# Prefix projections ahead of their norm factor, FFN scratch filled DRAM to DRAM, and the sample tokens in a 160-column tile

## What was changed

The prefix projects `x * gamma` without its norm factor. The factor, one number a token, is multiplied in where the products leave PSUM (`pre_k`, `pre_v`, `pre_z`), and the contribution of the shift is computed once as a bias (four products of the shift with the weights, in two bf16 parts). The channel sums of the next tile stand ahead of the gate maxima in VectorE's order. The first adaLN pieces are loaded in the order 2, 3, 0, 1, with 3 buffers for them instead of 4.

The scratch is filled by DMAs from DRAM to DRAM with a cast, issued by GpSimd during the prefix; nothing of it passes through SBUF.

The FFN has 9 passes instead of 8 plus the sample's: pass 0 holds block 1 and the sample (160 columns) and runs in blocks 3 to 5 with slabs read from the scratch into 5 slots; pass 1 holds the other three blocks of tile 0 (384 columns) and runs in blocks 6 to 9; the other seven are as before.

```diff
+TA = 128 + TS
-        early = lambda k: 1 <= k <= 5
+        LE = 3
+        early = lambda k: 1 <= k <= LE
...
+        MO = [2, 3, 0, 1, 4, 5, 6, 7, 8, 9, 10, 11]
...
+        NF = NMT + 1
+        FL = [("up", s) for s in range(32)] + [("dn", s) for s in range(32)]
+        def cols_of(f):
+            return TA if f == 0 else 384 if f == 1 else 512
+        slot_a = [uT[:, 10:18, :], uT[:, 18:26, :], fs[0][:, :, :], fs[1][:, :, :], h2T[1][:, :, :]]
+        def slab_of(f, i):
+            return slot_a[i % 5] if f == 0 else fs[i % 2][:, :, :]
...
         def ffn_upto(k, x, pos):
-            if 2 <= k <= 5:
-                n = 4 * (k - 2) + (x >= 9) + (x >= 11) + (x >= 12) + (x >= 14)
...
+            if 3 <= k <= 5:
+                f, n = 0, max(0, x - 8) if k == 3 else 8 + 56 * (16 * (k - 4) + x) // 32
+            else:
+                f, q = divmod(k - 2, 4)
...
# TensorE, in ffn
-                            i = e.matmul(pb, lhsT=fs[q % 2][:, kc, ...], rhs=h2T[u % 2][:, kc, :], ...)
+                            m = e.matmul(pb[:, 0:N], lhsT=slab_of(f, i)[:, kc, ...], rhs=h2_of(f)[:, kc, :], ...)
# TensorE, before the blocks
+            def bias(key, n, w, ncols):
+                pb = ring((key,), "d_bias", n + 2)
+                for part in range(2):
+                    for kc in range(KC):
+                        i = e.matmul(pb[:, 0:ncols], lhsT=shb[:, part, kc:kc + 1].to_broadcast([128, 128]), rhs=w(kc), ...)
+                i.then_inc(S("p_bias"), 1)
...
-            mod(0)
-            n1p(0)
-            mod(1)
-            n1p(1)
-            mod(2)
-            mod(3)
+            mod(2)
+            n1p(0)
+            mod(3)
+            for b in range(4):
+                pkv(0, b, C_K, "pk", "d_kp4", "p_kp4")
+            mod(0)
+            mod(1)
+            e.wait_ge(S("d_bias"), 2)
+            bias("bk", 1, lambda kc: win[:, kc, C_K:C_K + 512], 512)
# ScalarE: gamma pass straight from x
-                    i = act(hTp[t % 2][:, c, :], hTp[t % 2][:, c, :], AF.Identity, scale=gam[:, 0, 0, c:c + 1], bias=modT[:, c, 0:1])
+                    i = act(hTp[t % 2][:, c, :], xr[t % 2][:, c, :], AF.Identity, scale=gam[:, 0, 0, c:c + 1])
# VectorE: factor at the eviction
-                tt(hTp[t % 2][:, :, b * 128:(b + 1) * 128], px(t, b), rsp[t % 2][...].unsqueeze(1).to_broadcast([128, KC, 128]), ALU.mult, "d_hp")
+                stt(Kp4[b], bank(place[("pk", t, b)]), rst[t % 2][:, b:b + 1], bkr, ALU.mult, ALU.add, "d_kp4")
# GpSimd
+            def keep_slab(i):
...
+                for h in range(4):
+                    e.dma_start(out=dst[:, 2 * h:2 * h + 2, :], in_=src[:, 2 * h:2 * h + 2, :]).then_inc(S("st_w%d" % (i // 2)), 16)
...
+            load_wa(8)
+            keep_slab(0)
+            load_wa(9)
+            keep_slab(1)
+            keep_slab(2)
+            load_wa(10)
+            keep_slab(3)
+            load_wa(11)
+            for i in range(4, 16):
+                keep_slab(i)
-            def load_sl(q):
...
-            def store_sl(q):
...
# the DMA queue of x tiles and slabs
+            e.wait_ge(S("ld_wk"), 16)
             e.dma_start(out=xr[1][:], in_=xp_d[1]).then_inc(S("ld_xr1"), 16)
+                if f == 0:
+                    e.wait_ge(S("st_w%d" % (i // 2)), 128)
+                    if i < 2:
+                        e.wait_ge(S("p_pkv"), 1)
+                        e.wait_ge(S("p_stp"), NPT)
+                    elif i < 4:
+                        e.wait_ge(S("p_mod"), 8 + i)
+                    elif i == 4:
+                        e.wait_ge(S("d_rp"), 4 * NPT)
```

More of the change, by code:

```diff
@@ L283, in n1p @@
                 e.wait_ge(S("d_rp"), 4 * t + 4)
-                e.matmul(ring(("n1p", t), "a_rsp", 2 * t + 1), lhsT=ones_f[:, :], rhs=rsp[t % 2], start=True, stop=True).then_inc(S("p_np"), 1)
+                pb = ring(("n1p", t), "a_rsp", 2 * t + 1)
+                for b in range(4):
+                    i = e.matmul(pb[:, b:b + 1], lhsT=rsp[t % 2][:, b * 128:(b + 1) * 128], rhs=ones_f[:, 0:1], start=True, stop=True)
+                i.then_inc(S("p_np"), 1)
+            def bias(key, n, w, ncols):
+                pb = ring((key,), "d_bias", n + 2)
+                for part in range(2):
+                    for kc in range(KC):
+                        i = e.matmul(pb[:, 0:ncols], lhsT=shb[:, part, kc:kc + 1].to_broadcast([128, 128]), rhs=w(kc), start=(part == 0 and kc == 0), stop=(part == 1 and kc == KC - 1))
+                i.then_inc(S("p_bias"), 1)
             def pz(t):
                 e.wait_ge(S("a_hgp"), t + 1)
+                if t == 0:
+                    e.wait_ge(S("d_gam"), 2)
                 pb = ring(("z", t), "d_gtp", 11 * t + 1)
@@ L491, in ffn @@
[L491 to L501, removed]
+                            m = e.matmul(pb[:, 0:N], lhsT=slab_of(f, i)[:, kc, (s % 4) * 128:(s % 4 + 1) * 128], rhs=h2_of(f)[:, kc, :], start=(kc == 0), stop=(kc == KC - 1))
@@ L511, in ffn @@
                         for j in range(8 * g, 8 * g + 8):
-                            i = e.matmul(pb, lhsT=w[:, j, :], rhs=uT[:, j, :], start=(j == 0), stop=(j == 31))
+                            m = e.matmul(pb[:, 0:N], lhsT=w[:, j, :], rhs=u_of(f)[:, j, :], start=(j == 0), stop=(j == 31))
                         if g == 3:
[L514 to L524, removed]
+                            m.then_inc(S("p_dn"), 1)
@@ L541, in tensor_program @@
+            bias("bk", 1, lambda kc: win[:, kc, C_K:C_K + 512], 512)
+            e.wait_ge(S("d_wg"), 1)
+            bias("bz", 2, lambda kc: wg[:, kc, :], 8)
+            pz(0)
+            pgates_a(0)
+            for b in range(4):
+                pkv(0, b, C_V, "pv4", "d_vp", "p_vp")
+                if b == 0:
+                    pgates_b(0)
+                if b == 1:
+                    pgates_c(0)
+            for t in range(1, NPT):
                 pz(t)
-                if t > 0:
-                    pstate(t - 1)
+                n1p(t)
+                pstate(t - 1)
@@ L544, in tensor_program @@
                 for b in range(4):
[L545 to L551, removed]
+                    pkv(t, b, C_K, "pk", "d_kp4", "p_kp4")
                     if b == 1:
@@ new lines, in scalar_program @@
+            for t in range(NPT):
+                nxt = t + 1 < NPT
+                pre_rs(t)
+                if t == 0:
+                    for b in range(4):
+                        pre_sq(1, b)
+                    pre_g(0)
+                    pre_x(1, 0, KC)
+                    pre_e(0)
+                    continue
+                if nxt:
+                    pre_x(t + 1, 0, 2)
+                pre_g(t)
+                if nxt:
+                    pre_x(t + 1, 2, KC)
+                    pre_sq(t + 1, 0)
+                    pre_sq(t + 1, 1)
+                    pre_sq(t + 1, 2)
+                else:
@@ L930, in scalar_program @@
-                if late and nxt:
-                    pre_pass(t + 1, 0, KC)
-                if nxt2:
-                    for b in range(0 if t == 0 else 3 if late else 2, 4):
-                        pre_sq(t + 2, b)
+                pre_e(t)
+                if nxt:
+                    pre_sq(t + 1, 3)
+                if t == 2:
+                    e.wait_ge(S("ld_ck"), 32)
+                    act(knb[:, :, :, :], knf[:, :].rearrange("p (k d) -> p k d", d=64).unsqueeze(2).to_broadcast([128, 2, 2, 64]), AF.Copy, "a_ckb")
@@ new lines, in ffn @@
+                        pb = bank(place[("dn", f, c)])
+                        if f == 0:
+                            stt(xrs[:, c, :], pb[:, 128:TA], modT[:, 40 + c, 1:2], xrs[:, c, :], ALU.mult, ALU.add)
+                        w0, w1 = ((0, 128), (128, 512), (0, 512))[min(f, 2)]
+                        xv = xr[xt_of(f) % 2][:, c, w0:w1]
+                        if f == NF - 1 and c == KC - 1:
+                            for w in range(0, 512, 256):
+                                stt(xv[:, w:w + 256], pb[:, w:w + 256], modT[:, 40 + c, 0:1], xv[:, w:w + 256], ALU.mult, ALU.add, "d_y")
+                            continue
@@ new lines, in vector_program @@
+            mod_add(2)
+            mod_add(3)
+            e.wait_ge(S("d_mod"), 2)
+            gammas(0, gn1T, 8)
+            e.wait_ge(S("d_gam"), 1)
+            for c in range(4, KC):
+                ts(hTp[0][:, c, :], xr[0][:, c, :], gam[:, 0, 0, c:c + 1], ALU.mult, "d_gam" if c == KC - 1 else None)
+            mod_add(0)
+            mod_add(1)
+            e.wait_ge(S("d_mod"), 4)
+            cp(shb[:, 0, :], modT[:, 0:8, 0], "d_bias")
+            e.wait_ge(S("d_bias"), 1)
+            tt(shb[:, 1, :], modT[:, 0:8, 0], shb[:, 0, :], ALU.subtract, "d_bias")
@@ new lines, in vector_program @@
+            pre_r(1, 0)
+            pre_r(1, 1)
+            e.wait_ge(S("p_bias"), 1)
+            cp(bkr, bank(place[("bk",)]), "d_bias")
+            pre_r(1, 2)
+            pre_r(1, 3)
+            e.wait_ge(S("p_bias"), 2)
```

(54 more changed lines are left out.)

445 lines of the change are left out of this document (181 added, 264 removed).

## The computation

```python
def trunk_layer(x, c, mixers, ...):
    sh1, sc1, ga1, sh2, sc2, ga2 = ada_modulation(c, w_ada, b_ada, x.dtype)   # silu(c) @ w_ada
    h = rmsnorm(x, g_norm1) * (1 + sc1) + sh1
    z = h @ w_in                  # mLSTM q|k|v|o-gate|i|f, attention q|k|v: 2824 columns
    ...
    h_m, attn, state = mixers(mq, mk, mv, log_i, log_f, aq, ak, av, sinks)
    ...
    x = x + ga1 * mix             # mix = concat(h_m, attn) @ w_out
    h2 = rmsnorm(x, g_norm2) * (1 + sc2) + sh2
    u = jnp.square(jax.nn.relu(h2 @ w_up))      # 1024 -> 4096
    x = x + ga2 * (u @ w_down)                  # 4096 -> 1024
    return x, state
# mixers: mLSTM in chunks with a carried state (C, n, m), and banded attention.
# x_prompt: 4 sequences of 8192 tokens; x_sample: 8 sequences of 32 tokens, with cached state.
```

## The kernel as it stood

| | value |
|---|---|
| median of 3 runs | 1791.57 us |
| profiled execution, its own time | 1791.25 us |
| its span (slowest core) | 1789.6 us |
| spans of the 8 cores | 1779.2 to 1789.6 us |
| TensorE busy | 1652.3 us, 92% |
| VectorE busy | 1003.3 us, 56% |
| ScalarE busy | 812.5 us, 45% |
| mean DMA rate | 145 GB/s |

### Its profile

How to read it: one execution, slowest core, us unless ns; L and a number is a source line. 1 busy time by engine, 2 the same in 40 slices (tenths; PEclk the granted TensorE clock), 3 DMA queues, 4 the chain that set the end, 5 groups by cost and what they waited for, 6 DMA issues and landing times.

```text
span 1789.6 us, 38538 instructions; the slowest of 8 cores (1779.2 to 1789.6 us)
## 1 busy us (share of the span) xinstructions
PE 1652.3 (92%) x13468; PEld 976.2 (55%) x13670; DVE 1003.3 (56%) x2755; ACT 812.5 (45%) x1532; POOL 91.9 (5%) x172
## 2 busy tenths in 40 slices
PE   1689977886999999999999999999999999999999
PEld 0345545674555555555555555555555555555444
DVE  4267656775655565556555655566556556654321
ACT  4577534663543454335434553455345533542120
POOL 2120011100000000000000000000000000000100
PEclk9999987998999999999999999999999999999999
DMA  9899868897234533452245224532452235224644
GB/s 194 182 201 220 188 102 226 155 209 229 107 113 131 174 107 106 130 179 105 91 131 184 97 103 130 177 107 107 130 177 107 107 130 166 95 95 122 193 149 159
DMA packets 50202, 260.10 MB, mean 145 GB/s; under 512 B 5728, under 2 KB 9984, under 8 KB 26336
## 3 DMA queue, kind: packets, MB, share of 16 engines
q1 hardware_dynamic: 26448, 173.71, 29.5%
q0 software_dynamic: 22848, 82.74, 20.8%
q10 hardware_dynamic: 720, 1.18, 0.2%
HBM read 260.99 MB, written 34.48 MB: 165 GB/s over the span
## 4 chain that ended last, share of the span: by engine, by line
PE 76%; DMA 10%; ACT 6%; issue 4%; DVE 3%; POOL 0%; DVEq 0%; ACTq 0%; POOLq 0%; SPq 0%
PE psp L512 24%; PE psp L490 20%; PE psp L249 13%; PE psp L341 6%; PE psp L474 6%; ACT sb_uT L679 3%; DMA sb_h2T<-w_ada 2%; DMA wdn_s<-sb_uT 2%; ACT sb_PmA L679 2%; DMA sb_uT<-w_down 1%; DMA wup_s<-sb_fs 1%; PE psp L454 1%; PE psp L442 1%; DMA sb_fs<-wup_s 1%; DMA sb_xr<-xp 1%
## 5 line engine op out<-in xcount | busy, mean ns | idle before, releaser
L490 PE MATMUL psp<-sb_h2T,sb_fs 128*128 128x512 bf16 x1973 | 459.3, 379 | 6.0 <-issue 2.1
L512 PE MATMUL psp<-sb_uT,sb_fs 128*128 128x512 bf16 x1975 | 459.0, 379 | 5.9 <-issue 2.2
L512 PEld LDWEIGHTS psp<-sb_uT,sb_fs 128*128 128x128 bf16 x2048 | 192.6, 98 | 206.4 <-issue 5.0
L490 PEld LDWEIGHTS psp<-sb_h2T,sb_fs 128*128 128x128 bf16 x2048 | 192.3, 98 | 205.4 <-issue 5.5
L679 ACT ACTIVATE sb_uT<-psp 128x512 bf16<-128x512 f32 (+1 forms) x294 | 177.1, 602 | 237.2 <-PE psp L490 217.2
L1069 DVE SCALAR_TENSOR_TENSOR sb_xr<-psp,sb_modT,sb_xr 128x128 f32<-128x128 f32 (+1 forms) x321 | 120.1, 424 | 271.3 <-PE psp L474 130.6
L249 PE MATMUL psp<-sb_win,sb_hT 128*128 128x512 bf16 (+3 forms) x1018 | 227.9, 363 | 9.0 <-ACT sb_PmA L679 5.3
L1059 DVE TENSOR_TENSOR sb_uT<-sb_uT 128x512 bf16<-128x512 bf16 x256 | 108.2, 423 | 180.2 <-ACT sb_uT L679 178.1
L249 PEld LDWEIGHTS psp<-sb_win,sb_hT 128*128 128x128 bf16 (+1 forms) x1056 | 104.0, 100 | 114.4 <-issue 24.1
L679 ACT ACTIVATE sb_sq<-sb_xr 128x1024 f32<-128x1024 f32 x44 | 90.9, 2066 | 109.1 <-DVE sb_rs L1079 82.7
L341 PE MATMUL psp<-sb_hT,sb_win 128*128 128x128 bf16 (+1 forms) x2112 | 125.8, 218 | 3.4 <-DVE sb_GA L1059 3.4
(11 more groups left out here) (231 smaller groups left out, 1826.0 us busy)
## 6 DMA issues: line engine op xcount, KB each, us to landing
sb_fs<-wup_s SPq DMA_DIRECT2D x64, 1024.0 KB, 5.8
sb_fs<-wdn_s SPq DMA_DIRECT2D x64, 1024.0 KB, 6.6
sb_xr<-xp SPq DMA_DIRECT2D x8, 2048.0 KB, 14.1
sb_xb<-xmb SPq DMA_DIRECT2D x32, 512.0 KB, 9.1
ym<-sb_xr POOLq DMA_DIRECT2D x56, 256.0 KB, 5.8
sb_xr<-xm POOLq DMA_DIRECT2D x12, 1024.0 KB, 8.2
sb_fs<-w_ada POOLq DMA_DIRECT2D x24, 256.0 KB, 21.0
sb_h2T<-w_ada POOLq DMA_DIRECT2D x24, 256.0 KB, 27.9
```

Of the source, the lines that this page charges most:

```text
L490: i = e.matmul(pb, lhsT=fs[q % 2][:, kc, (s % 4) * 128:(s % 4 + 1) * 128], rhs=h2T[u % 2][:, kc, :], start=(kc == 0), stop=(kc == KC - 1))
L512: i = e.matmul(pb, lhsT=w[:, j, :], rhs=uT[:, j, :], start=(j == 0), stop=(j == 31))
```

## On the chip

Run time went up by 0.52%.

The changed kernel takes 1803.13 us (median of 6 runs, 1796.84 to 1837.44) against 1792.12 us before, measured beside it: ratio 1.0052, 95% interval 1.0034 to 1.0069. It is slower by half a per cent, a small loss that the interval keeps clear of zero, where 1742 us, a gain of 50 us, was predicted. One of the six executions (1837.44 us) was disturbed, with a lower clock on half of the cores, and is left out of the ratio.

A forecast was written before the change was run, and what follows sets the result against it. From about 450 us TensorE alone was taken to hold the kernel, busy 394.3 of 400 us. 1791.6 - 30 (first full tile) - 15 (prefix) - 5 (early blocks) = 1741.6, say 1742 us; range 1715 to 1775.

The forecast's parts named there:

- The prefix becomes 15 us shorter: At the prefix's start, products no longer wait for the norm's serial chain (99.72 to 131.92 us): 15 us expected.
- The blocks ahead of block 6 gain 5 us, and pass 0's extra 21 us of TensorE work are paid out of its idle time: Early blocks, 250 to 450 us: some 5 us gained after 21 us of added work fill TensorE's 41 us idle.
- The 13.4 us of slab waits that were to be gained: Early blocks: the chain runs through slab traffic and TensorE waits 13.4 us for it; only some 5 us counted.
- The first full tile loses a quarter of its columns, 30 us: TensorE-bound part from about 450 us: first full tile has 384 columns instead of 512, so 30 us leave it.
- The bytes stay about the same: DMA traffic: a store is saved and a reload of all slabs added, so bytes stay about the same.
- The other side that was named: Scratch copies take DMA engines from x loads and adaLN weights; prefix and early blocks end 50 us later; 1797 us; slower 0.11.

## Looking back

### Why the prediction was wrong

The changed kernel took 1803.13 us, 1.0052 times the kernel before (1.0034 to 1.0069); 50 us less were forecast. The main cause, and the one that decides the sign, is one wait at the end of the prefix. The last adaLN piece, which is not wanted before the second gate, is multiplied by TensorE at the end of prefix tile 7, ahead of block 0. In the change it is issued at 211.78 us (175.90 before) and lands 41.50 us later, so TensorE stands idle for 16.44 us and block 0 starts 17.6 us later than before. With only the last two of these products moved into block 0, block 0 started at 255.4 instead of 272.4 us and the kernel took 1786.89 us, 0.9971 times the kernel before (0.9959 to 0.9982). A second loss of about the same size, 18.3 us, lies in blocks 3 to 5; its size is measured, its cause only in part. Set against the forecast, the end of a core is 61 us off: 32.6 us in the prefix, 23.1 in the blocks ahead of block 6 and 5.7 behind.

Step by step:

**"The prefix becomes 15 us shorter": wrong.** Tile 7 started 7.2 us earlier (211.3 instead of 218.5 us, median of the cores), half of the 15. The k products of tile 0, which no longer wait for the norm, did start 26 us earlier, but the tile's gate products started 9.3 us later (68.7 instead of 59.4 us): they now stand behind the fourth adaLN piece, used at 56.52 us, and the products of the bias, which were in no term of the forecast. The forecast also did not follow what the end of the prefix waits for. With three buffers instead of four for the adaLN pieces the last load is issued 36 us later, and it then stands behind the copies of four of the 16 slabs into the scratch. The copies behind it are not to blame: with those 12 left out the piece was used at 251.6 instead of 253.4 us, and with them held back at 250.0. The four ahead are: with all copies behind it, and the issue no earlier, it was used at 234.7 us and block 0 started at 252.3 us. The Trainium skill, "DMA: Bandwidth & Descriptors", section "Two DMAs through the same engine are not ordered", says that within one queue of one DMA engine the descriptors start in order. The runs agree with that order: 18.7 us came from the four ahead, 1.8 to 3.4 us from the twelve behind. What a fourth buffer, and with it an earlier issue, would have done with the four copies ahead was not tried.

Even with the wait gone the prefix is not shorter than before (255.4 against 254.8 us): the 7 us that tile 7 is ahead are lost again before block 0. From 211 to 255 us, on the slowest core with the products moved, the granted clock was 0.76 and the DMA share 1.03, where the kernel before has 0.89 and 0.46 from 218 to 255 us. TensorE's waits there were for VectorE and ScalarE, the longest of them 2.9 us, and none for a DMA; whether the clock, the full DMA engines or the new order of the products cost the 7 us was not tried.

**"The blocks ahead of block 6 gain 5 us, and pass 0's extra 21 us of TensorE work are paid out of its idle time": wrong.** Blocks 3 to 5 took 106.3 instead of 88.0 us. The size of the work was about right: TensorE's busy time in them rose by 23.2 us, from 71.1 to 94.3 (medians of the cores). The step that failed is to take its idle time for room: only 4.9 us of the 23.2 came out of idle time, and the rest made the blocks longer. The idle time was counted over the whole stretch from 250 to 450 us, much of it outside these three blocks. In blocks 4 and 5 of the changed kernel TensorE was busy for 35.0 of 38.9 and 34.5 of 37.5 us at a clock of 1.00, so little was left to take. The 13.4 us of slab waits that were to be gained were read from core 0, the slowest; the median of the cores waited 6.4 us for the same two tiles.

How the pass's cost divides is known only in bounds. With 64 instead of 512 products in the pass these three blocks took 101.9 us, and without the pass 90.3 us. So the pass costs at least 16.0 us and 448 of its products at least 4.4 us, since the clock in blocks 4 and 5 fell from 1.00 to 0.77 and 0.75 when they were gone. The other 11.6 us, a difference of two runs at about the same clock, go with the rest: the evictions on ScalarE, the squares and sums on VectorE, the slab loads and the other 64 products. Those two engines' work was in none of the terms of the forecast. Putting blocks 4 and 5 into the order of steps of blocks 1 to 3 changed nothing with the pass in them (106.4 us). The copies did not pace them: with 12 of 16 left out the DMA share of block 4 fell from 0.88 to 0.58 and that of block 3 from 0.99 to 0.14, and the three blocks still took 103.7 us. What holds them at 90.3 us with no FFN in them, against 88.0 us before with the sample's FFN, is open. The order of steps is a suspect, since with no FFN anywhere blocks 1 to 3 took 24.2 to 25.3 us each in the old order and blocks 4 and 5 took 32.2 and 32.9 us in the new one.

**"The first full tile loses a quarter of its columns, 30 us": right in mechanism, a little large.** Blocks 6 to 9 took 159.4 instead of 184.1 us, 24.7 us less. A part of the difference is a count: 459.3 us were divided by the 1973 products that the trace recorded, where the kernel has 2048 of them, which makes a quarter of a tile 28.7 us. TensorE's busy time in these blocks fell by 26.5 us (180.5 on core 0 before, 154.0 on core 7 after), and its idle time grew by 3 us. Later blocks kept their steps, as counted.

**"The bytes stay about the same": right for what the DMA engines moved**, 260.13 MB against 260.10 MB. What was read from device memory rose, from 260.99 to 277.77 MB, with 34.48 MB written in both: the copies still read and write all that the loads and stores did, and the reload of 16 slabs comes on top. The two stretches with room were filled: from 200 to 250 us the DMA share went from 0.59 to 1.01, from 300 to 350 us from 0.71 to 1.00.

The other side that was named was 1797 us, by scratch copies that take the DMA engines from the adaLN weights and the x loads. Half of it happened: the copies did delay an adaLN piece and with it block 0, and block 6 started 35.7 us later than before, where 20 us earlier was counted. The loss in blocks 3 to 5 was not theirs. That side deserved more than it got: the profile before showed a DMA share of 0.84 to 1.05 in the first 200 us, and the change both put more into it and took away a buffer of the loads that end it.

The sum as measured: 17.6 + 18.3 - 0.2 - 24.7 + 0.4 = +11.4 us at the end of a core.

### What to carry to other kernels

When loads are put into a stretch whose DMA engines are already full, look for the last transfer that an in-order engine waits for there: when it is issued, which buffer it needs, and what stands ahead of it in its queue. A product that is wanted late belongs behind the work that is wanted now; moving two of them was worth 0.8% here.

Idle time of TensorE, summed over a stretch, is not room for more groups. Here 4.9 of 23.2 us found room. Ask block by block what the engine is idle for, on more than one core, and count a group's eviction and what follows it beside its products.

### What the runs showed of the hardware

- Products with few columns have a floor. The weight loads of the 32-column products start every 0.025 us and those of the 160-column products every 0.069 us (medians in the traces, granted clock 0.84 to 1.00). The Trainium skill, "TensorE: Matmul & The Clock Gate", section "Wait — 56ns, not 53.3ns?", gives the start-to-start time as columns / 2.4 GHz + 2.5 ns, never under about 25 ns; for 160 columns that is 69 ns, and the trace agrees with both.
- Less work can cost clock. With 64 instead of 512 products in pass 0 the granted clock of blocks 4 and 5 was 0.77 and 0.75 instead of 1.00, the mean over a stretch that changes between the two levels of 2.4 and 1.2 GHz, and 48 unchanged products of 512 columns took 14.6 instead of 11.3 us. An experiment that takes work from TensorE can therefore understate what the work cost.
- A quarter of an adaLN piece, 256 KB as it lands, took 20 to 28 us at the median. The last piece took 41.50 us behind four copies; with all copies behind it, it had landed 12.6 us after its issue (median of the cores).
- A saved wait can come back through another queue: with all copies late, slab loads that waited for them held an x block back in the same queue, and block 2 grew from 24.2 to 42.2 us.
